# A 256-token transformer block on one core: index queries, index scores and attention trimmed to the causal part

## The chip, the cores and the metric

The kernel runs on one core of one Trainium2 chip. The metric is the device time of one execution in microseconds. The kernel before takes 1980.43 us, the median of 3 runs (1979.83 to 1983.59).

## What is computed

One block with sparse attention, a short convolution and a mixture of experts, for 256 tokens of width 2048, all in fp32. The change is in the sparse attention. Each query scores every key with 16 small index heads, keeps the 64 best keys among those at or before its own position (`k_top = min(256, 256 // 4)`), and attends to these alone:

```python
rel = relu(einsum('bqhd,bsd->bqhs', iqb, ik32) * IDX_DIM ** -0.5)
score = einsum('bqhs,bqh->bqs', rel, iwb * IDX_HEADS ** -0.5)
causal = key_pos[None, :] <= q_pos[:, None]
score = where(causal[None], score, neg)
_, sel = top_k(score, k_top)
...
valid = (sel <= q_pos[None, :, None])[:, :, None, None, :]
p = softmax(where(valid, logits, neg))
o = einsum('bqgrk,bqkgd->bqgrd', p, v_sel)
```

Queries 0 to 127 have no valid key beyond number 127, and queries 0 to 63 have at most 64 valid keys, so that all of them are selected whatever the scores are.

## The kernel before

Five engines run programs written by hand, with loops (`Fori`), and wait for one another on counting semaphores. `full[name]` counts how often a bank or buffer was filled, `free[name]` how often it was emptied; `filled(...)` and `emptied(...)` wait for them, and the table `PLAN` gives the counts of each phase. Weights stream through six slots of SBUF (w0 to w5, `weight_slots`), 2 MB each. SyncE issues all weight loads in a fixed order, and each waits until its slot is free (`claim`). PSUM has eight banks: A0, A1 (projections), L0, L1 (index scores and logits), T0, T1 (transposes), O (attention output), M (sums for the modulation rows).

The 256 tokens are held as the columns of `hT` (line 760: 16 chunks of 128 features by 256 tokens). Where queries lie on partitions there are two halves h of 128 queries, h = 0 for the first. The stages near the change:

- *Index stage* (TensorE lines 845 to 856, two loop iterations of two units b). A unit is one 2 MB slot of index-query weights. TensorE makes two projections (`project`, line 753, into A0 and A1, for all 256 tokens: 16 matmuls of 128 weights columns and 256 moving columns each), ScalarE copies them to `qs` (line 538), and for each of the two and each half TensorE multiplies them with `ikd`, which holds the index keys twice on the diagonal, so that 512 columns are the scores of two heads for 256 keys (line 855). ScalarE applies ReLU into `rel` (line 543) and VectorE adds both heads, weighted, to `score` (line 1273). VectorE frees the L bank (line 1271) when it takes up the buffer `rel`.
- *Top-k* (VectorE lines 1287 to 1295): adds the causal mask, then eight rounds of MAX8 and MATCH_REPLACE8 for each half over 256 keys, then a compare and a scaling leave the additive mask `amask`, which is 0 for a selected key and -3e38 for another.
- *Attention loop* (TensorE lines 859 to 925, four iterations i, one for each key/value head). TensorE makes eight projections: two for queries, six for the convolution branch. Between them stand `logits(n)` (line 864), `turn(n)` (four transposes of the probabilities, line 872) and `values(n)` (line 882), for n = 0 to 3, where n % 2 is the half of queries and n // 2 a pair of heads. VectorE masks and takes maxima (`masked`, lines 1316 to 1322), ScalarE exponentiates (line 560), VectorE normalises, ScalarE copies the transposes to `pT` (line 580). In the same loop VectorE computes four units of modulation weights per iteration (`modulation`, 16 steps over a slot, lines 1210 and 1212) and TensorE sums each over partitions with a matrix of ones (`spread_sum`, lines 897 and 899); the matmul of line 897 also frees the slot. `mod_row` (line 1305) takes the sum and frees the bank M.
- *Gate stage* (line 945 on): needs the slot w2 with the output weights of both branches first (line 950). VectorE frees w2 after the last projection of the loop (line 1370).

TensorE's order within an iteration of the attention loop, from the code:

```python
block_of(3, 0, 0); block_of(3, 0, 1); staged(0)
block_of(0, 1, 0); staged(1); logits(0); logits(1)
spread_sum(0); block_of(0, 1, 1); spread_sum(1)
block_of(1, 2, 0); logits(2); logits(3); spread_sum(2)
block_of(1, 2, 1); block_of(2, 3, 0); turn(0); turn(1)
block_of(2, 3, 1); values(0); values(1)
turn(2); turn(3); spread_sum(3); values(2); values(3)
```

VectorE's order is: modulation twice, `masked(0)`, `masked(1)`, `mod_row` twice, modulation, convolution, `masked(2)`, `masked(3)`, `normalise(0)`, `normalise(1)`, `mod_row`, convolution, `normalise(2)`, `normalise(3)`, modulation, `mod_row`. In the first iteration the first modulation stands behind the top-k.

## Time and profile before

| | |
|---|---|
| median of 3 runs | 1980.43 us |
| profiled execution | 1985.24 us |
| its span | 1983.4 us |
| mean granted TensorE clock | 0.963 |
| busy: TensorE matmul, VectorE, ScalarE, GpSimd | 94%, 35%, 21%, 12% |
| mean HBM traffic over the span | 315 GB/s |

Times in the profile are microseconds from the start of the span. A clock of 1.00 is 2.4 GHz, 0.50 is 1.2 GHz. PE is TensorE's matmul, PEld its weight load, which overlaps the matmuls; DVE is VectorE, ACT ScalarE. The length of a group in a timeline runs to the modelled end of its last matmul, which overlaps the next one's start; the pitch between matmuls comes from the starts. What stands in brackets is the idle time before and what ended it. An fp32 matmul leaves two records.

### The profile page before, as it was taken

The numbers are of one execution on the slowest core, as the hardware profiler recorded it, in microseconds if no ns is written. First come the engines' busy times: TensorE is split into PE (matmuls) and PEld (weight loads), VectorE is DVE, ScalarE is ACT, GpSimd is POOL, SyncE is SP. The second block draws the span as 40 slices with busy tenths as digits, with TensorE's granted clock in tenths as the row PEclk, the third lists the DMA queues.
The fourth block names the chain that finished last, engine by engine and source line by source line (L and its number), as shares of the span: only waits on it lengthen the run. The fifth ranks groups of instructions, "written<-read, shape, count | busy, mean of one in ns | idle before, by whom it ended". The sixth has DMA issues, their size and how long they took to land.

```text
span 1983.4 us, 26579 instructions
## 1 busy us (share of the span) xinstructions
PE 1863.6 (94%) x9971; PEld 1093.8 (55%) x9971; DVE 689.6 (35%) x1341; ACT 420.5 (21%) x598; POOL 246.5 (12%) x125
## 2 busy tenths in 40 slices
PE   4599989999899999998699999999999999999995
PEld 0187678888899999797433333333333333333331
DVE  0011586686434434334542222222222222222223
ACT  1001111111332332433111211211112112112111
POOL 1000000000555555474000000000000000000000
PEclk7789999999899999999599999999999999999997
DMA  9934568784766766795489999999999999999991
GB/s 398 406 107 149 190 212 290 225 279 153 247 203 217 257 203 213 242 291 195 202 362 424 425 414 417 422 415 417 420 414 419 419 415 418 417 415 423 415 397 43
DMA packets 230585, 624.31 MB, mean 315 GB/s; under 512 B 10240, under 2 KB 186392, under 8 KB 187032
## 3 DMA queue, kind: packets, MB, share of 16 engines
q1 hardware_dynamic: 228784, 619.34, 81.8%
q10 hardware_dynamic: 1772, 4.59, 0.6%
q8 instruction: 17, 0.28, 0.1%
q14 instruction: 12, 0.10, 0.0%
HBM read 621.80 MB, written 2.10 MB: 315 GB/s over the span
## 4 chain that ended last, share of the span: by engine, by line
PE 86%; DMA 6%; DVE 5%; ACT 1%; issue 1%; DVEq 0%; SPq 0%; ACTq 0%
PE bank_A L1113 22%; PE bank_T L1099 11%; PE bank_A L760 11%; PE bank_L L1065 6%; PE bank_L L950 6%; DMA weight_slots<-in_w_ada 5%; PE bank_OM L1088 4%; PE bank_A L966 3%; PE bank_A L967 3%; PE bank_A L965 3%; PE bank_T L1088 3%; DVE ada_acc L1212 2%; PE bank_L L1074 2%; PE bank_A L1127 1%; PE bank_A L1019 1%
## 5 line engine op out<-in xcount | busy, mean ns | idle before, releaser
L1113 PE MATMUL bank_A<-weight_slots,region_m 128*64 128x512 f32 x2048 | 452.0, 594 | 1.2 <-ACT region_m L708 1.2
L1113 PEld LDWEIGHTS bank_A<-weight_slots,region_m 128*64 128x64 f32 x2048 | 144.2, 137 | 299.1 <-issue 299.1
L760 PE MATMUL bank_A<-region_a,weight_slots 128*128 128x256 f32 x1344 | 300.6, 385 | 2.3 <-DVE region_a L1240 2.3
L760 PEld LDWEIGHTS bank_A<-region_a,weight_slots 128*128 128x128 f32 x1344 | 258.0, 193 | 40.9 <-issue 5.7
L1099 PE MATMUL bank_T<-weight_slots,region_m 128*64 128x512 f32 x1024 | 232.3, 595 | 1.5 <-DVE region_m L1635 1.5
L1619 DVE TENSOR_TENSOR x_resid<-x_resid,bank_OM 128x512 f32<-128x512 f32 x130 | 83.5, 684 | 398.5 <-PE bank_OM L1088 398.5
L1212 DVE SCALAR_TENSOR_TENSOR ada_acc<-weight_slots,c_T,ada_acc 128x256 f32<-128x256 f32 x360 | 188.7, 524 | 12.9
L446 POOL TENSOR_TENSOR weights_low<-weight_slots,weights_high 128x1024 fp32r<-128x1024 f32 x64 | 157.7, 2474 | 200.7 <-ACT weights_high L592 198.9
L1639 DVE TENSOR_TENSOR region_m<-bank_T,probs_T 128x1024 f32<-128x1024 f32 x32 | 39.2, 1224 | 333.0 <-PE bank_T L1099 333.0
L965 PE MATMUL bank_A<-h_high,weights_high 128*128 128x256 f32 x512 | 147.8, 289 | 0.0
L966 PE MATMUL bank_A<-h_low,weights_high 128*128 128x256 f32 x512 | 144.8, 283 | 0.0
L967 PE MATMUL bank_A<-h_high,weights_low 128*128 128x256 f32 x512 | 144.8, 283 | 0.0
L1099 PEld LDWEIGHTS bank_T<-weight_slots,region_m 128*64 128x64 f32 x1024 | 70.6, 137 | 134.3 <-issue 132.6
L712 ACT ACTIVATE region_m<-bank_A 128x512 f32<-128x512 f32 x32 | 19.1, 597 | 543.7 <-PE bank_A L1113 543.7
L1065 PE MATMUL bank_L<-region_h,region_m 128*64 128x512 f32 x528 | 123.4, 610 | 1.1 <-DVE region_m L1464 1.1
L950 PE MATMUL bank_L<-region_b,weight_slots 128*128 128x256 f32 x512 | 115.7, 385 | 7.4 <-DMA weight_slots<-in_w_b_out 7.4
L950 PEld LDWEIGHTS bank_L<-region_b,weight_slots 128*128 128x128 f32 x512 | 97.8, 194 | 20.7 <-issue 7.6
L966 PEld LDWEIGHTS bank_A<-h_low,weights_high 128*128 128x128 f32 x512 | 98.2, 192 | 0.4
L965 PEld LDWEIGHTS bank_A<-h_high,weights_high 128*128 128x128 f32 x512 | 98.2, 192 | 0.4
L967 PEld LDWEIGHTS bank_A<-h_high,weights_low 128*128 128x128 f32 x512 | 98.2, 192 | 0.0
L592 ACT ACTIVATE weights_high<-weight_slots 128x1024 fp32r<-128x1024 f32 x64 | 66.5, 1053 | 119.8 <-PE bank_A L967 88.9
L783 PE MATMUL bank_OM<-weight_slots,c_T 128*32 128x512 f32 x256 | 46.5, 868 | 47.9 <-DMA weight_slots<-in_w_ada 35.2
(290 smaller groups left out, 1831.6 us busy)
## 6 DMA issues: line engine op xcount, KB each, us to landing
weight_slots<-in_w_e_gate SPq DMA_DIRECT2D x128, 1024.0 KB, 9.4
weight_slots<-in_w_e_up SPq DMA_DIRECT2D x128, 1024.0 KB, 11.5
weight_slots<-in_w_e_down SPq DMA_DIRECT2D x64, 2048.0 KB, 9.1
weight_slots<-in_w_ada SPq DMA_DIRECT2D x48, 2048.0 KB, 9.5
weight_slots<-in_w_in SPq DMA_DIRECT2D x38, 2048.0 KB, 13.5
weight_slots<-in_w_o SPq DMA_DIRECT2D x8, 2048.0 KB, 11.1
weight_slots<-in_w_a_up SPq DMA_DIRECT2D x16, 512.0 KB, 4.1
weight_slots<-in_w_b_out SPq DMA_DIRECT2D x8, 1024.0 KB, 8.1
```

Source lines behind the costliest of these rows:

```text
L446: g.tensor_tensor(ringL[:, m % 4], half_block(m), ringH[:, m % 4].bitcast(F32), ALU.subtract)\
L760: last = mm(bank[name][:, 0:S], w[:, k, j * P:(j + 1) * P], hT[:, k, :], start=(k == 0), stop=(k == KC - 1))
L950: last = mm(bank[name][:, 0:S], w[:, 8 * half + q, j * P:(j + 1) * P], src[:, q, :], start=(q == 0), stop=(q == 7))
L965: mm(o, wh, hH[:, k, :], start=(k == 0), stop=False)
L966: mm(o, wh, hL[:, k, :], start=False, stop=False)
L967: last = mm(o, wl, hH[:, k, :], start=False, stop=(k == KC - 1))
L1065: last = mm(pairL[g * TILE:(g + 1) * TILE, q * 512:(q + 1) * 512], pg[:, h, :], RH[:, at:at + 512], start=(h == 0), stop=(h == HALVES - 1) ...
L1088: mm(bank[banks[g]], pt[rows, h * P:(h + 1) * P], ysb[rows, q * 512:(q + 1) * 512], start=True, stop=True).then_inc(cmb_done, 1)
L1099: last = mm(pairT[g * TILE:(g + 1) * TILE, q * 512:(q + 1) * 512], actT[:, js, :], w[:, j, g, q * 512:(q + 1) * 512], start=(js == 0), sto ...
L1113: last = mm(A0[g * TILE:(g + 1) * TILE, :], hsel[:, ks % HC, ks // HC, :], w[:, g, k, :], start=(ks == 0), stop=(ks == KC - 1), skip_group ...
L1212: ins = v.scalar_tensor_tensor(out=dst, in0=w[:, k - k0, :], scalar=cs, in1=dst, op0=ALU.mult, op1=ALU.add)
L1619: v.tensor_tensor(o, o, bank[banks[n // 2 % len(banks)][g]], ALU.add).then_inc(add_done, 1)
```

## The change

The first half's work is cut to what the causal mask leaves. `PART` gives the rows and keys of each half: rows 64 to 127 and 128 keys for the first, all rows and 256 keys for the second. The projections of index queries leave out tokens 0 to 63; their rows of `amask` stay the causal mask. In the attention loop the first half (n = 0 and n = 2) has 128 keys: its logits have 256 columns for 512, `turn` makes two transposes for four, and `values` two matmuls for four. The key and value projections, all other projections, the loads and the order of the engines' programs stay. In the top-k the loop variable `r` is renamed `turn`, as `r` now names rows.

```diff
--- before.py
+++ after.py
 
 SLOTS = 6
 ROUNDS = (("O", "M"), ("T0", "T1"))
+PART = ((slice(TOPK, P), P), (slice(0, P), S))
 ENDS = (("O", "M"), ("T0", "T1"), ("A0", "A1"), ("L0", "L1"))
 
 
                         filled(act, f"A{j}", "idx", i, b)
                         if j == 1:
                             act.sem_inc(slot_free[f"w{1 + b}"], 1)
-                        a.activation(qs[:, j, :], bank[f"A{j}"][:, 0:S], ACT.Copy).then_inc(full[f"qs{j}"], 1)
+                        a.activation(qs[:, j, TOPK:], bank[f"A{j}"][:, TOPK:S], ACT.Copy).then_inc(full[f"qs{j}"], 1)
                     for j in range(2):
                         for h in range(HALVES):
                             filled(act, f"L{h}", "idx", i, 2 * b + j)
                             emptied(act, f"rel{h}", "idx", i, 2 * b + j)
-                            a.activation(rel[:, h, :], bank[f"L{h}"], ACT.Relu).then_inc(full[f"rel{h}"], 1)
+                            r, n = PART[h]
+                            a.activation(rel[r, h, 0:2 * n], bank[f"L{h}"][r, 0:2 * n], ACT.Relu)\
+                                .then_inc(full[f"rel{h}"], 1)
 
 
             with act.Fori(0, KV) as i:
 
                     act.wait_ge(lg_ready, i * 4 + n + 1)
                     for h in range(2):
-                        a.activation(pb[:, n, h * S:(h + 1) * S], pb[:, n, h * S:(h + 1) * S], ACT.Exp,
+                        keys = (n % 2 + 1) * P
+                        o = pb[:, n, h * keys:(h + 1) * keys]
+                        a.activation(o, o, ACT.Exp,
                                      bias=st[:, 8 + 2 * n + h:9 + 2 * n + h],
                                      accum_out=st[:, 16 + 2 * n + h:17 + 2 * n + h]).then_inc(exp_ready, 1)
 
                     filled(act, f"T{n % 2}", "main", i, n // 2)
                     if n >= 2:
                         act.wait_ge(pv_done, i * 2 + n - 1)
-                    a.activation(pT[:, n % 2, :], bank[f"T{n % 2}"], ACT.Copy).then_inc(full[f"pT{n % 2}"], 1)
+                    used = 2 * (n % 2 + 1) * P
+                    a.activation(pT[:, n % 2, 0:used], bank[f"T{n % 2}"][:, 0:used], ACT.Copy)\
+                        .then_inc(full[f"pT{n % 2}"], 1)
                 filled(act, "O", "main", i)
                 act.sem_inc(free["vst"], 1)
                 a.activation(RB[:, bass.ds(i * 512, 512)], bank["O"], ACT.Copy).then_inc(free["O"], 1)
             def unit(n):
                 return W[:, n, :].rearrange("p (k n) -> p k n", k=KC)
 
-            def project(name, phase, i, pos, n, j, first=False):
+            def project(name, phase, i, pos, n, j, first=False, t0=0):
 
                 emptied(pe, name, phase, i, pos)
                 w = unit(n)
                 for k in range(KC):
                     if first:
                         pe.wait_ge(h_ready, k + 1)
-                    last = mm(bank[name][:, 0:S], w[:, k, j * P:(j + 1) * P], hT[:, k, :],
+                    last = mm(bank[name][:, t0:S], w[:, k, j * P:(j + 1) * P], hT[:, k, t0:],
                               start=(k == 0), stop=(k == KC - 1))
                 return last
 
                 for b in range(2):
                     slot(1 + b, "idx", i)
                     for j in range(2):
-                        project(f"A{j}", "idx", i, b, 1 + b, j).then_inc(full[f"A{j}"], 1)
+                        project(f"A{j}", "idx", i, b, 1 + b, j, t0=TOPK).then_inc(full[f"A{j}"], 1)
                     for j in range(2):
                         filled(pe, f"qs{j}", "idx", i, b)
                         pe.sem_inc(free[f"A{j}"], 1)
                         for h in range(HALVES):
                             emptied(pe, f"L{h}", "idx", i, 2 * b + j)
-                            last = mm(bank[f"L{h}"], qs[:, j, h * P:(h + 1) * P], ikd[:, :], start=True, stop=True)
+                            if h == 0:
+                                last = mm(bank["L0"][TOPK:P, 0:S], qs[:, j, TOPK:P],
+                                          ikd[:, :].rearrange("p (a s) -> p a s", a=2)[:, :, 0:P],
+                                          start=True, stop=True)
+                            else:
+                                last = mm(bank["L1"], qs[:, j, P:], ikd[:, :], start=True, stop=True)
                             last.then_inc(full[f"L{h}"], 1)
 
             pe.wait_ge(kd_ready, 2)
 
                     j, h = n // 2, n % 2
                     emptied(pe, f"L{n % 2}", "main", i, n // 2)
-                    mm(bank[f"L{n % 2}"], qs[:, j, h * P:(h + 1) * P], RH[:, bass.ds(i * 512, 512)],
+                    keys = RH[:, bass.ds(i * 512, 512)].rearrange("p (a s) -> p a s", a=2)[:, :, 0:(h + 1) * P]
+                    mm(bank[f"L{n % 2}"][:, 0:2 * (h + 1) * P], qs[:, j, h * P:(h + 1) * P], keys,
                        start=True, stop=True).then_inc(full[f"L{n % 2}"], 1)
 
                 def turn(n):
 
                     filled(pe, f"pb{n}", "main", i)
                     emptied(pe, f"T{n % 2}", "main", i, n // 2)
-                    for q in range(4):
+                    for q in range(2 + 2 * (n % 2)):
                         last = nc.tensor.transpose(bank[f"T{n % 2}"][:, q * P:(q + 1) * P],
                                                    pb[:, n, q * P:(q + 1) * P], ident[:, :])
                     last.then_inc(full[f"T{n % 2}"], 1)
                     j, h = n // 2, n % 2
                     filled(pe, f"pT{n % 2}", "main", i, n // 2)
                     pe.sem_inc(free[f"T{n % 2}"], 1)
-                    for s in range(HALVES):
+                    for s in range(h + 1):
                         for a in range(2):
+                            at = ((h + 1) * a + s) * P
                             last = mm(bank["O"][a * HEAD:(a + 1) * HEAD, j * S + h * P:j * S + (h + 1) * P],
-                                      vst[:, s, :], pT[:, n % 2, (2 * a + s) * P:(2 * a + s + 1) * P],
-                                      start=(s == 0), stop=(s == HALVES - 1), skip_group_check=True)
-                            if a == 1 and s == 0:
+                                      vst[:, s, :], pT[:, n % 2, at:at + P],
+                                      start=(s == 0), stop=(s == h), skip_group_check=True)
+                            if a == h and s == 0:
                                 last.then_inc(free[f"pb{n}"], 1)
                     if n == 3:
                         last.then_inc(full["O"], 1)
                         for h in range(HALVES):
                             filled(dve, f"rel{h}", "idx", i, 2 * b + j)
                             dve.sem_inc(free[f"L{h}"], 1)
+                            r, n = PART[h]
                             for a in range(2):
                                 ins = v.scalar_tensor_tensor(
-                                    out=score[:, h, :], in0=rel[:, h, a * S:(a + 1) * S],
-                                    scalar=iw[:, h, bass.ds(i * 8 + 4 * b + 2 * j + a, 1)],
-                                    in1=score[:, h, :], op0=ALU.mult, op1=ALU.add)
+                                    out=score[r, h, 0:n], in0=rel[r, h, a * n:(a + 1) * n],
+                                    scalar=iw[r, h, bass.ds(i * 8 + 4 * b + 2 * j + a, 1)],
+                                    in1=score[r, h, 0:n], op0=ALU.mult, op1=ALU.add)
                                 if a == 0:
                                     link(ins)
                                 else:
 
             enter("topk")
             for h in range(HALVES):
-                link(v.tensor_tensor(work[:, h, :], score[:, h, :], amask[:, h, :], ALU.add))
-            for r in range(TOPK // 8):
+                r, n = PART[h]
+                link(v.tensor_tensor(work[r, h, 0:n], score[r, h, 0:n], amask[r, h, 0:n], ALU.add))
+            for turn in range(TOPK // 8):
                 for h in range(HALVES):
-                    cur = work if r == 0 else score
-                    link(v.max(st[:, 8 + 8 * h:16 + 8 * h], cur[:, h, :]))
-                    link(v.match_replace(score[:, h, :], st[:, 8 + 8 * h:16 + 8 * h], cur[:, h, :], NEG))
+                    r, n = PART[h]
+                    cur = work if turn == 0 else score
+                    link(v.max(st[r, 8 + 8 * h:16 + 8 * h], cur[r, h, 0:n]))
+                    link(v.match_replace(score[r, h, 0:n], st[r, 8 + 8 * h:16 + 8 * h], cur[r, h, 0:n], NEG))
             for h in range(HALVES):
-                link(v.tensor_tensor(work[:, h, :], work[:, h, :], score[:, h, :], ALU.is_equal))
-                link(v.tensor_scalar(amask[:, h, :], work[:, h, :], NEG, None, ALU.mult))
+                r, n = PART[h]
+                link(v.tensor_tensor(work[r, h, 0:n], work[r, h, 0:n], score[r, h, 0:n], ALU.is_equal))
+                link(v.tensor_scalar(amask[r, h, 0:n], work[r, h, 0:n], NEG, None, ALU.mult))
             leave("topk")
 
             def modulation(n, b, phase, i, pos=None):
                     h = n % 2
                     filled(dve, f"L{n % 2}", "main", i, n // 2)
                     emptied(dve, f"pb{n}", "main", i)
-                    p3 = pb[:, n, :].rearrange("p (a s) -> p a s", a=2)
-                    v.scalar_tensor_tensor(out=p3, in0=bank[f"L{n % 2}"].rearrange("p (a s) -> p a s", a=2),
+                    keys = (h + 1) * P
+                    p3 = pb[:, n, 0:2 * keys].rearrange("p (a s) -> p a s", a=2)
+                    v.scalar_tensor_tensor(out=p3,
+                                           in0=bank[f"L{n % 2}"][:, 0:2 * keys].rearrange("p (a s) -> p a s", a=2),
                                            scalar=HEAD ** -0.5,
-                                           in1=amask[:, h, :].unsqueeze(1).to_broadcast([P, 2, S]),
+                                           in1=amask[:, h, 0:keys].unsqueeze(1).to_broadcast([P, 2, keys]),
                                            op0=ALU.mult, op1=ALU.add).then_inc(free[f"L{n % 2}"], 1)
                     dve.wait_ge(free[f"L{n % 2}"], before(f"L{n % 2}", "main", i, n // 2) + 2)
                     link(v.tensor_reduce(st[:, 24 + 2 * n:26 + 2 * n], p3, AX, ALU.max))
                     dve.wait_ge(exp_ready, i * 8 + 2 * n + 2)
                     link(v.reciprocal(st[:, 24 + 2 * n:26 + 2 * n], st[:, 16 + 2 * n:18 + 2 * n]))
                     for a in range(2):
-                        o = pb[:, n, a * S:(a + 1) * S]
+                        keys = (n % 2 + 1) * P
+                        o = pb[:, n, a * keys:(a + 1) * keys]
                         last = v.tensor_scalar(o, o, st[:, 24 + 2 * n + a:25 + 2 * n + a], None, ALU.mult)
                     last.then_inc(full[f"pb{n}"], 1)
```

## Rows read from the trace of the kernel before

**Rows 1.** The page, part 4: the chain that ended last, by line, shares of the span

```profile
PE bank_A L1113 22%; PE bank_T L1099 11%; PE bank_A L760 11%; PE bank_L L1065 6%; PE bank_L L950 6%; DMA weight_slots<-in_w_ada 5%; PE bank_OM L1088 4%; PE bank_A L966 3%; PE bank_A L967 3%; PE bank_A L965 3%; PE bank_T L1088 3%; DVE ada_acc L1212 2%; PE bank_L L1074 2%; PE bank_A L1127 1%; PE bank_A L1019 1%
```

**Rows 2.** Windows: length, busy (records) of PE, PEld, DVE, ACT, POOL; PEclk, DMA share, GB/s

```profile
146.00:222.00 76.00, 74.94 (x295) 57.20 (x296) 14.08 (x30) 12.52 (x24) 0.00 (x0) 0.96 0.65 205
...
243.00:263.00 20.00, 10.43 (x41) 8.16 (x40) 18.31 (x39) 1.95 (x7) 0.00 (x0) 0.83 0.32 105
263.00:297.00 34.00, 33.86 (x178) 28.61 (x178) 25.96 (x62) 4.63 (x15) 0.00 (x0) 1.00 0.77 248
1000.00:1983.00 983.00, 960.88 (x4514) 339.70 (x4510) 251.85 (x488) 189.51 (x227) 0.00 (x0) 0.99 0.96 397
```

**Rows 3.** Timeline of TensorE, index stage: start, length, line, count, idle time before and releaser

```profile
185.21 13.98 PE L760 MATMUL bank_A<-region_a,weight_slots 128*128 128x256 f32 x64
199.02 2.97 PE L855 MATMUL bank_L<-ik_diag,q_stage 128*128 128x512 f32 x6
202.25 1.13 PE L855 MATMUL bank_L<-ik_diag,q_stage 128*128 128x512 f32 x2 [0.26 <-DVEq L1271]
203.22 13.98 PE L760 MATMUL bank_A<-region_a,weight_slots 128*128 128x256 f32 x64
```

**Rows 4.** Window within L839; weight loads of L897 (busy, mean ns); timeline of TensorE, L897 and L899

```profile
138.00:142.00 4.00, 4.00 (x38) 4.00 (x37) 0.00 (x0) 0.00 (x0) 0.00 (x0) 1.00 0.01 4
...
L897 PEld LDWEIGHTS bank_OM<-ada_acc,ones 128*128 128x128 f32 x32 | 5.5, 197 | 17.7 <-issue 14.9 <-DVE mod_rows L1305 2.6
...
327.88 0.38 PE L897 MATMUL bank_OM<-ada_acc,ones 128*128 128x128 f32 x2
328.10 0.39 PE L899 MATMUL bank_OM<-ada_acc,ones 128*128 128x128 f32 x2
```

**Rows 5.** Timeline of ScalarE, index stage

```profile
199.31 0.38 ACT L538 ACTIVATE q_stage<-bank_A 128x256 f32<-128x256 f32 x1 [6.61 <-PE bank_A L760]
200.16 0.60 ACT L543 ACTIVATE region_h<-bank_L 128x512 f32<-128x512 f32 x1 [0.47 <-PE bank_L L855]
```

**Rows 6.** Timeline of VectorE: index scores, top-k, first mask step

```profile
203.89 1.11 DVE L1273 SCALAR_TENSOR_TENSOR region_h<-region_h,idx_w 128x256 f32<-128x256 f32 x2 [0.27 <-DVE region_h L1273]
...
225.31 0.43 DVE L1291 MAX8 stats<-region_h 128x8 f32<-128x256 f32 x1
...
225.85 0.41 DVE L1292 MATCH_REPLACE8 region_h<-stats,region_h 128x256 f32<-128x256 f32 x1
...
241.06 0.42 DVE L1294 TENSOR_TENSOR region_h<-region_h 128x256 f32<-128x256 f32 x1
...
258.98 0.68 DVE L1316 SCALAR_TENSOR_TENSOR region_h<-bank_L,attn_mask 128x512 f32<-128x512 f32 x1
```

**Rows 7.** Timeline of TensorE, first iteration of the attention loop

```profile
251.12 0.79 PE L897 MATMUL bank_OM<-ada_acc,ones 128*128 128x128 f32 x2 [7.39 <-DVE ada_acc L1212]
...
262.63 0.49 PE L897 MATMUL bank_OM<-ada_acc,ones 128*128 128x128 f32 x2 [2.18 <-DVE mod_rows L1305]
```

**Rows 8.** Chain of waits in order of time, attention loop; timeline of TensorE, its third `spread_sum`

```profile
286.63 0.87 PE bank_T L872 x8
...
294.41 1.02 PE bank_OM L882 x16
...
318.97 1.72 PE bank_L L864 x4
321.07 8.35 DMA weight_slots<-in_w_ada
...
337.75 0.48 PE L897 MATMUL bank_OM<-ada_acc,ones 128*128 128x128 f32 x2 [0.64 <-DVE ada_acc L1212]
```

**Rows 9.** Timeline of TensorE, first matmuls of the gate stage

```profile
502.23 9.63 PE L950 MATMUL bank_L<-region_b,weight_slots 128*128 128x256 f32 x32 [7.38 <-DMA weight_slots<-in_w_b_out]
```

**Rows 10.** Windows at the lower clock: end of L839, around the gate stage's start

```profile
142.00:146.00 4.00, 4.00 (x21) 4.00 (x21) 0.00 (x0) 0.00 (x0) 0.00 (x0) 0.50 0.00 0
497.00:507.00 10.00, 4.77 (x11) 3.88 (x12) 7.15 (x4) 4.33 (x5) 5.33 (x2) 0.50 1.09 354
```

## The prediction

> **What bounds the kernel now.** I read the page first for its chain of waits: of the lines of this change only L760, the projections, has a share to speak of, 11%, with both loops in it [rows 1]. The windows by stage come next [rows 2]. From 146 to 222 us (index queries and scores) TensorE is busy 74.94 of 76 us. Then VectorE runs the top-k while TensorE works ahead with the first projections of the attention loop. From 243 to 263 TensorE is busy only 10.43 of 20 us while VectorE is busy 18.31. In the rest of the attention loop TensorE is busy nearly all the time (33.86 of 34 us from 263 on). From 1000 us on the DMA engines are the bound (share 0.96), but SyncE starts the expert loads only after the "spread2" stage, so whatever is gained before that moves the whole expert stage earlier. Last, the timelines of TensorE and VectorE say which wait ends last in each of these places.
>
> **Index projections, on the path.** Eight calls of `project` stream 192 columns for 256. Two of them are 64 matmul records (an fp32 matmul is recorded as two, and each call has 16), from 185.21 to 199.02 us: 13.81 / 64 = 215.8 ns a record [rows 3], which is 256 columns twice at 2.4 GHz (213.3 ns) and 2.5 ns. With 192 columns that law gives 162.5 ns. 8 x 32 records x 53.3 ns = **13.65 us**. What could keep it: each record needs a weight load of 128 columns, which the change leaves alone. Its price is bounded by two rows. With 16 moving columns (L839) 38 records pass in 4 us, 105 ns each, at a granted clock of 1.00 [rows 4]; with 128 moving columns (L897, L899) a pair takes 0.22 us, 110 ns each, which is again 2 x 128 / 2.4 + 2.5 [rows 4]. So the load hides under a 128-column stream and must hide under 192. The mean length of one load record, 197 ns [rows 4], is no floor, since the loads of L897 have it at that pitch of 110. If it were one, the saving would be 256 x 18.8 = 4.8 us; that is the lower bound. The Trainium skill ("TensorE: Matmul & The Clock Gate", section "Back-to-back issue gap") has a rule that speaks against this edit: in streams of load and matmul pairs the spacing is set by both, about 81 ns at 128 columns and 131 ns at 512. By that slope, as an estimate from the page, 64 columns are worth 8.3 ns a pass, and 512 passes save 4.3 us.
>
> **Index scores.** Per unit the eight records of L855 take 199.02 to 203.22 = 4.20 us [rows 3]. L0 now streams 256 columns for 512 and its ReLU takes 0.38 for 0.60 us (a 128x256 against a 128x512 copy on ScalarE [rows 5]), so VectorE starts 0.43 + 0.22 = 0.65 us sooner. TensorE's last matmul of the unit waits until VectorE takes up `rel1` [rows 3], which comes after one L0 group: two steps of 128 elements less, 0.27 us. 0.65 + 0.27 = 0.92 us for each of the first three units, **2.76 us**. In the fourth, TensorE runs ahead anyway and VectorE is the chain: it starts 0.65 sooner and two of its four groups (1.38 us each [rows 6]) are 0.27 shorter: **1.19 us**.
>
> **Top-k, on VectorE, on the path.** Half 0 works on 128 keys for 256 (64 partitions for 128 change nothing by themselves). VectorE's 512-element mask step takes 0.68 us, a 256-element tensor-tensor 0.42 us [rows 6]: 0.26 us for 256 elements, so 0.133 us for 128. MAX8 (0.43) and MATCH_REPLACE8 (0.41) [rows 6] have no shorter row; between nothing saved and half their time saved I take the 0.133: at that rate 256 elements leave them a fixed 0.15 us, as they leave the tensor-tensor of 0.42. Eight of each, one add and one compare, 18 x 0.133, and 0.07 for the tensor-scalar (taken at half of that) = **2.47 us** (bounds 0.3 and 3.7). The modulation after it keeps its length.
>
> **First iteration of the attention loop.** TensorE waits 7.39 us for the first modulation and 2.18 us for `mod_row` [rows 7]; both end with VectorE, so VectorE's chain counts and the 0.43 us off `logits(0)` do not. `masked(0)` loses 0.27 twice (L1316, L1321): **0.53 us**. Up to the second `spread_sum` the gain is 13.65 + 2.76 + 1.19 + 2.47 + 0.53 = **20.60 us**. TensorE's first wait shrinks to about 5.1 us (it is 0.92 + 0.43 us early with its own work, VectorE 3.66 us); its second is 1.7 us if the projection between them starts at the lower clock, and 3.4 us if not.
>
> **The rest of the loop.** Per iteration: `logits(0)` has half of 0.86 us (four records in 1.72 us [rows 8]): 0.43. `logits(2)` is hidden: the third `spread_sum` already waits 0.64 us for the modulation, and that waits for a DMA issued after the first `spread_sum` [rows 8]; a shorter `logits(2)` makes the wait about 1.07. `turn(0)`: two of eight transposes in 0.87 us [rows 8], 0.22. `values(0)`: one of four pairs in 1.02 us [rows 8], 0.26. `turn(2)` and `values(2)` likewise, with the copies to `pT` on ScalarE between them shorter too: 0.50. Behind the third `spread_sum` that is 0.98 us. Iteration 0: 0.98; 1 and 2: 1.41 each; iteration 3: 0.43 + 0.22 = 0.65, since the gate stage waits for w2, whose slot is freed after the loop's last projection and whose load lands at 502.2; TensorE waits 7.38 us there [rows 9], and what `values` and the last `turn` save only makes that wait about 8.1. Sum 0.98 + 2.82 + 0.65 = **4.45 us**.
>
> **What moves and could collide.** Loads keep their order and only their times move. The last of the four index loads waits for a slot that is freed when the second projection pair ends (181.1) and is needed at 203.2 [rows 3]; a 2 MB load alone on the queue lands in 8.35 us [rows 8], which leaves over 12, and the shorter unit takes 4.3 of them. The loads behind it on SyncE are needed later still (w3 at 221.1). No queue is passed and no wait is added.
>
> **Sum.** 20.60 + 4.45 = **25.05 us**. The profiled execution took 1985.24 us (span 1983.4), 0.24% above the median 1980.43; against it the sum gives 1960.2, against the median **1955.4 us**. Unknown inside the forecast: the top-k price (+2.1, -1.2), and the clock at the gate stage. It was 0.50 from 497 to 507 us, 4.8 us of it after work had resumed [rows 9, 10], which costs half of that, 2.4 us; I let this shift by 1.2 either way. The forecast's own range is 1952.5 to 1959.
>
> **Rivals.** (a) *The weight load counts beside the columns.* Then the pitch is a line through 105 ns at 16 columns and 215.8 at 256, 186 ns at 192, and the projections save 7.6 us instead of 13.65: 1961.5 us. Worst, the 197 ns floor: 1964.2. Against it stands the 110 ns row at 128 columns, where such a line would want 157. (This is the rule of the Trainium skill's page "TensorE: Matmul & The Clock Gate", section "Back-to-back issue gap"; with its own slope the sum would be 1964.7. The rows at 128 and 256 columns do not agree with it.) (b) *The clock falls again in the first iteration.* The two waits of TensorE become more alike, about 5.1 and 1.7 to 3.4 us; if the granted clock is 0.50 once the attention loop is bound by TensorE again, a cold restart that VectorE hides today costs up to 3 us: 1958.4. Against: after today's 2.18 us wait the clock stays 1.00 [rows 2, 7]. (c) *VectorE's short instructions gain nothing*: 2.1 us of top-k and 1.9 of scores and mask (7 x 0.27) are gone: 1959.4. (d) *Slower: the index stage runs at the lower clock.* L839, streaming few columns beside full weight loads, brought the clock from 1.00 to 0.50 while TensorE had no idle time [rows 4, 10]. The trimmed projections stream less per load. If they too are answered with 0.50, the stage's remaining 52 us of TensorE work (8 x 5.2 and 4 x 2.6) take 104, and the kernel ends near 1980.4 - 25 + 52 = 2007 us. It decides once more than 25 us of that work run at half clock. Against it: L839 streamed a sixteenth of the columns; 192 columns fill 160 of 162.5 ns. (e) *The gain is taken back by a load* between the index stage and the end of the loop: within 0.2% only if over 21 us were lost, and no wait of that size has a cause here.
>
> **How the numbers follow.** About 0.2% (4 us) is what a measurement of this kernel can tell from no change. Forecast 72%, (a) 8%, (b) 8%, (c) 7%, (d) 3%, (e) 2%. The predicted time is the forecast's, 1955.4. The range from 1951.5 (forecast with the largest top-k and clock gain) to 1961.5 takes in (b), (c) and the nearer end of (a). Faster 0.95, same 0.02, slower 0.03.
>
> **What would show it.** L760 at 192 columns: two projections in 10.4 us (11.9 under (a)). The eight records of L855 in 3.3 us. From the first MAX8 to the last mask step 2.3 us less. TensorE's wait at the first L897 near 5.1 us, and clock 1.00 from 245 us on. Iterations of the attention loop 1.4 us shorter. The wait at L950 near 8.1 us, its start near 477 us for 502.2. The prediction is wrong if the pitch in the index stage is over 170 ns, if the clock there is below 0.90, or if a distance behind the gate stage's first matmul changes by over 2 us.

## The result, and the profile after

| | before | after |
|---|---|---|
| median (4 executions each) | 1982.01 us | 1962.55 us |
| lowest to highest | 1979.83 to 1986.38 | 1960.53 to 1965.42 |
| profiled execution, its span | 1985.24, 1983.4 | 1960.53, 1958.8 |
| mean granted clock in it | 0.963 | 0.968 |

The ratio is 0.9904 with the interval 0.9888 to 0.9920: 19.0 us less, between 15.9 and 22.2. The sum said 25.05. The two profiled executions lie 24.7 us apart, as the sum has it, and that agreement misleads: of before one of the slower executions was profiled, of after the fastest. What follows reads the profile by distances within the trace and takes times from many executions.

The windows of the changed kernel, where those of before were [rows 2]:

```profile
146.00:206.00 60.00, 59.38 (x303) 50.02 (x303) 12.56 (x31) 10.83 (x25) 0.00 (x0) 0.96 0.67 213
...
224.00:244.00 20.00, 13.62 (x54) 10.89 (x54) 17.85 (x39) 2.62 (x10) 0.00 (x0) 0.83 0.32 105
244.00:277.00 33.00, 32.43 (x170) 27.53 (x170) 25.25 (x63) 3.91 (x12) 0.00 (x0) 1.00 0.80 255
```

The index stage is 16 us shorter. Behind it (224 to 244, formerly 243 to 263) VectorE is the busy engine as before, 17.85 of 20 us for 18.31; TensorE, which waits less there, is busy 13.62 us for 10.43. TensorE's timeline in the index stage, for [rows 3]:

```profile
176.85 10.56 PE L767 MATMUL bank_A<-region_a,weight_slots 128*128 128x192 f32 x64
187.34 0.65 PE L863 MATMUL bank_L<-ik_diag,q_stage 128*64 128x256 f32 x2
187.92 1.13 PE L867 MATMUL bank_L<-ik_diag,q_stage 128*128 128x512 f32 x2
188.98 0.65 PE L863 MATMUL bank_L<-ik_diag,q_stage 128*64 128x256 f32 x2
189.78 1.13 PE L867 MATMUL bank_L<-ik_diag,q_stage 128*128 128x512 f32 x2 [0.15 <-DVEq L1285]
190.74 10.56 PE L767 MATMUL bank_A<-region_a,weight_slots 128*128 128x192 f32 x64
```

Two projections now take 176.85 to 187.34, 10.49 / 64 = 163.9 ns a record; 162.5 was forecast. The unit's score matmuls take 3.40 us for 4.20, where 3.28 was forecast. L0 with 64 weight columns (line 863) takes 187.34 to 187.92, 0.58 us for two records of 256 columns that would stream in 0.43 (two passes each at 2.4 GHz), and L1 behind it 1.06 for 0.86. VectorE in the top-k and at the first mask step, for [rows 6]:

```profile
208.40 0.29 DVE L1308 MAX8 stats<-region_h 64x8 f32<-64x128 f32 x1
...
208.80 0.27 DVE L1309 MATCH_REPLACE8 region_h<-stats,region_h 64x128 f32<-64x128 f32 x1
...
223.03 0.29 DVE L1313 TENSOR_SCALAR attn_mask<-region_h 128x256 f32<-128x256 f32 x1
...
239.70 0.42 DVE L1335 SCALAR_TENSOR_TENSOR region_h<-bank_L,attn_mask 128x256 f32<-128x256 f32 x1
```

MAX8 over 128 keys takes 0.29 us for 0.43, MATCH_REPLACE8 0.27 for 0.41: 0.14 each, where 0.133 had been assumed. The top-k stretch from the first MAX8 to the last mask step is 208.40 to 223.32, 14.92 us; in the kernel before it ran from 225.31 to 242.59, 17.28. TensorE in the attention loop, for [rows 7, 8], and the chain of waits in order of time:

```profile
231.84 0.79 PE L911 MATMUL bank_OM<-ada_acc,ones 128*128 128x128 f32 x2 [5.04 <-DVE ada_acc L1226]
...
232.85 8.63 PE L767 MATMUL bank_A<-region_a,weight_slots 128*128 128x256 f32 x32
242.82 0.49 PE L911 MATMUL bank_OM<-ada_acc,ones 128*128 128x128 f32 x2 [1.33 <-DVE mod_rows L1323]
...
298.20 1.45 PE L877 MATMUL bank_L<-region_h,q_stage 128*128 x4
...
316.52 0.48 PE L911 MATMUL bank_OM<-ada_acc,ones 128*128 128x128 f32 x2 [0.87 <-DVE ada_acc L1226]
...
362.59 1.45 PE L877 MATMUL bank_L<-region_h,q_stage 128*128 x4
```

```profile
266.82 0.65 PE bank_T L885 x6
...
274.38 0.81 PE bank_OM L896 x12
...
298.36 1.29 PE bank_L L877 x4
```

The wait for the first modulation is 5.04 us (5.1 forecast), the second 1.33 (1.7, with the projection between them at the lower clock: 8.63 us). The third `spread_sum` of the second iteration waits 0.87 us for 0.64: here half of what `logits(2)` saves disappears, 0.23 of 0.43 us. The first transposes take 0.65 for 0.87, the first values 0.81 for 1.02, the logits 1.29 for 1.72. An iteration (298.20 to 362.59) takes 64.39 us; before it was 65.63 (318.81 to 384.44). The gate stage, for [rows 9]:

```profile
478.72 8.66 PE L964 MATMUL bank_L<-region_b,weight_slots 128*128 128x256 f32 x32 [8.13 <-DMA weight_slots<-in_w_b_out]
```

Its wait is 8.13 us (8.1 forecast). From the first index projection to this matmul it was 146.19 to 502.23 = 356.04 us; now it is 147.38 to 478.72 = 331.34. That is 24.70 us less, 0.35 from the sum. Part of that closeness is chance, since this distance differs between traces of one kernel: 356.04, 354.63 and 353.87 us for the kernel before (the last with idle matmuls in front, e10), and 330.41 to 331.91 for six traces of the changed kernel (e1, e6, e11, e12 and e13 beside this one). The means are 354.85 and 331.10, 23.75 us apart. So up to the gate stage 1.3 us are missing, and the larger part lies behind it. The first and last projection of the experts (the answer by line: the shortest, median and longest in ns, then the start of the first and of the last in us), before and after:

```profile
L1113 PE MATMUL bank_A<-weight_slots,region_m x2048: 592/592/644, 989.2 to 1939.3; 128*64 128x512 f32 x187
```

```profile
L1127 PE MATMUL bank_A<-weight_slots,region_m x2048: 592/592/644, 961.8 to 1911.8; 128*64 128x512 f32 x187
```

The expert stage takes 950 us in both. From the gate stage's first matmul to it there are 3.9 us less (487.0 and 483.1), and behind it 2.7 to 2.9 us more (44.1 and 47.0 from the rounded times). The first is in no part of the change, and the granted clock accounts for it. Behind the gate stage's first matmul the trace of before has a clock of 0.50 for about 5 us of its first matmuls, again from 811.0 to 814.4 and from 940.7 to 985.1; the changed kernel's has it for 3 us, at no time between 482 and 915, and from 915.3 to 956.3. That is some 9 us less at half clock. The short stretch around 800 us is in all five traces of kernels with the old index stage and top-k, and in three of the eleven with a shorter one (e12, e13, e14; e13 has it and e6, the same kernel, has not). So it goes with the execution; whether with the change too stays open. (Of 23 executions of the kernel before, the slowest took 1988.11 us at a mean clock of 0.962, the fastest but one 1979.45 at 0.970.) The second is a place in the trace. TensorE, last transposes of the expert loop and first matmul of the final combine, before:

```profile
1955.96 1.09 PE L1074 MATMUL bank_L<-ident,region_a 128*128 128x128 f32 x8 [1.12 <-ACT region_a L703]
1962.67 2.08 PE L1088 MATMUL bank_OM<-region_m,region_a 64*128 64x512 f32 x4 [5.61 <-issue]
```

and after:

```profile
1928.54 1.09 PE L1088 MATMUL bank_L<-ident,region_a 128*128 128x128 f32 x8 [1.12 <-ACT region_a L710]
1938.49 2.08 PE L1102 MATMUL bank_OM<-region_m,region_a 64*128 64x512 f32 x4 [8.85 <-issue]
```

Between them lies the overflow loop, seven turns that are all skipped. The bracket says that TensorE waited for no other engine ("issue"): 5.61 us before, 8.85 now.

The DMA queues tell what happens there. Queue q8 carries nothing but blocks of instructions, 16 KB each, 17 in the whole execution. Before, one is loaded in the 17 us ahead of the wait (at 1950.70, under running matmuls) and one in the wait (at 1958.24):

```profile
q8 instruction: 1, 0.02, 0.3%
```

```profile
q8 instruction: 1, 0.02, 1.5%
```

In the changed kernel none is loaded in the 24 us ahead of the wait and both are in it, one behind the other, at 1930.67 and 1934.11:

```profile
q8 instruction: 2, 0.03, 1.8%
```

So the longer wait has a second block to load, 3.4 us behind the first. That q8 loads TensorE's program is inferred from the experiments below: idle matmuls in front of that program bring its first block 5 us forward.

### The profile page after: what moved, and what is told of

Read it like the earlier page. It is cut to its first block, busy times and chain, and to the rows that moved or that the text cites. A ratio compares the mean times of both kernels' runs of the same rounds, so it can differ in the third digit from the quotient of the medians.

```text
span 1958.8 us, 26483 instructions
## 1 busy us (share of the span) xinstructions
PE 1833.9 (94%) x9923; PEld 1079.3 (55%) x9923; DVE 679.5 (35%) x1341; ACT 415.6 (21%) x598; POOL 246.9 (13%) x125
## 4 chain that ended last, share of the span: by engine, by line
PE 86%; DMA 6%; DVE 5%; issue 1%; ACT 1%; SPq 0%; DVEq 0%; ACTq 0%
PE bank_A L1127 23%; PE bank_T L1113 11%; PE bank_A L767 10%; PE bank_L L1079 6%; PE bank_L L964 6%; DMA weight_slots<-in_w_ada 6%; PE bank_OM L1102 4%; PE bank_A L980 3%; PE bank_A L981 3%; PE bank_A L979 3%; PE bank_T L1102 3%; DVE ada_acc L1226 2%; PE bank_L L1088 2%; PE bank_A L1141 1%; PE bank_A L1033 1%
## 5 line engine op out<-in xcount | busy, mean ns | idle before, releaser
L767 PE MATMUL bank_A<-region_a,weight_slots 128*128 128x256 f32 (+1 forms) x1344 | 285.9, 374 | 2.3 <-DVE region_a L1254 2.2
L767 PEld LDWEIGHTS bank_A<-region_a,weight_slots 128*128 128x128 f32 x1344 | 251.0, 193 | 34.3 <-issue 6.4
```

What stands on the lines that cost most here:

```text
L767: last = mm(bank[name][:, t0:S], w[:, k, j * P:(j + 1) * P], hT[:, k, t0:], start=(k == 0), stop=(k == KC - 1))
```

## Experiments

**The same kernel again, and before against itself.** No edit.

> The changed kernel once more. Theory A (the gain up to the gate stage is 25 us as worked out, and the shortfall of the measured median is spread between executions): the mean over five rounds is 23 to 26 us below the kernel before. Theory B (something behind the gate stage takes about 5 us back in most executions): again 19 to 20 us below. In both the distance from the first index projection to the first matmul of the gate stage is 331.3 us, 24.7 less than before.

> The kernel before against itself: shows how far two sets of executions of one program lie apart (both theories: within 0.1%), and gives a second trace of it. Theory A: the distance from the first index projection to the gate stage's first matmul is 356.0 us within 0.5 again. Theory C (the first trace had a slow index stage or loop by chance): it is about 351 us here.

The changed kernel: ratio 0.9898 (0.9881 to 0.9915), 20.2 us less. Before against itself: 1.0001 (0.9990 to 1.0011). The distance from the first index projection to the gate stage is 330.52 us in the changed kernel, and 354.63 in the kernel before, 1.4 less than in its first trace. Theory A, that the shortfall is only spread, falls: 25 us would be 0.9874, outside both intervals. Theory C explains those 1.4 us, not 5.

**The three parts alone.** The projections:

```diff
-                        project(f"A{j}", "idx", i, b, 1 + b, j)...
+                        project(f"A{j}", "idx", i, b, 1 + b, j, t0=TOPK)...
```

> Only the index projections are trimmed to 192 columns; scores, top-k and attention keep 256 keys (the first half's score rows 0 to 63 are left out, which changes no length). If the columns alone set the pitch: 13.7 us less than before. If the weight load counts beside them: 7.6. If the spread behind the gate stage hides it: less than 10.

Ratio 0.9924 (0.9908 to 0.9941): 15.1 us less. The columns alone set the pitch; with the weight load beside them it would have been 7.6. In its trace the L0 matmuls have 64 weight columns and still stream 512:

```profile
187.70 1.07 PE L859 MATMUL bank_L<-ik_diag,q_stage 128*64 128x512 f32 x2
188.71 1.12 PE L862 MATMUL bank_L<-ik_diag,q_stage 128*128 128x512 f32 x2
```

1.01 us for two records that stream in 0.86, and L1 behind them 1.05: going to and from the narrow weights costs 0.15 to 0.2 us a time. The first of these delays stands ahead of VectorE's chain in each unit, and it is about what the score matmuls above lack (3.40 for 3.28); that it is the cause is argued from these rows, not tested alone.

The attention loop alone (logits, masks, exponentials, transposes, values; nothing in the index stage or the top-k):

```diff
-                    for q in range(4):
+                    for q in range(2 + 2 * (n % 2)):
...
-                    for s in range(HALVES):
+                    for s in range(h + 1):
```

> Only the attention loop is trimmed. From my sum: 0.53 at the first mask and 4.45 in the rest of the loop, 5.0 us less than before. If a shorter loop is taken back at the gate stage: 2 us or less.

Ratio 1.0001 (0.9990 to 1.0011) over 12 executions: nothing gained of 5.0 us. This is the part whose gain is missing. Its trace has the long issue time:

```profile
1960.46 2.08 PE L1094 MATMUL bank_OM<-region_m,region_a 64*128 64x512 f32 x4 [8.60 <-issue]
```

The scores and the top-k alone (L0 with 256 columns, ReLU, VectorE's additions and top-k over `PART`):

```diff
+PART = ((slice(TOPK, P), P), (slice(0, P), S))
...
-                                out=score[:, h, :], in0=rel[:, h, a * S:(a + 1) * S],
+                                out=score[r, h, 0:n], in0=rel[r, h, a * n:(a + 1) * n],
```

> Only the first half's index scores and top-k are trimmed to 64 rows and 128 keys. My sum: 2.76 + 1.19 + 2.47 = 6.4 us less than before. If the three parts' measured gains add up to the whole (20.2): 5.0. Issue time at the end 5.6, as no matmul is taken out of the program.

Ratio 0.9967 (0.9955 to 0.9979): 6.5 us less, as my sum has it; the 5.0 that would fit the whole is inside the interval as well. Issue time 5.6 in this and in the projections' trace.

**Theory D: the place of the code.** Trimming the attention loop takes eight matmuls out of TensorE's program (four transposes, four for the values); the other two parts leave the count alone. If the long issue time comes from where the skipped loop's code now lies, eight matmuls put in front bring the short one back:

```diff
+            pe.wait_ge(const_ready, 1)
+            for _ in range(4):
+                nc.tensor.transpose(bank["T1"][0:8, 0:P], ident[:, 0:8], ident[:, :])
+            for _ in range(4):
+                mm(bank["T1"][:, 0:8], ident[:, :], ident[:, 0:8], start=True, stop=True)
             pe.wait_ge(cact_ready, 1)
```

> The attention-only kernel with eight tiny matmuls (4 transposes, 4 fp32) put at the very start of TensorE's program, where it waits for the first loads, so that its program has as many matmuls ahead of the expert loop as the kernel before (the trim takes out eight). Theory D (the 8.6 us of issue time ahead of the last combine, against 5.6 before, come from where the code lies, since eight instructions are gone): back to 5.6, and the time 3 us below e4_attention_only. Theory E (the longer issue time belongs to this execution's timing, not to the code's place): stays 8.6, no gain.

> The changed kernel with the same eight tiny matmuls at the start. Theory D: issue time ahead of the last combine 5.6 for 8.9, and about 3 us less than the changed kernel, near 1960. Theory E: no difference.

```profile
1958.79 2.08 PE L1099 MATMUL bank_OM<-region_m,region_a 64*128 64x512 f32 x4 [5.61 <-issue]
```

```profile
1928.38 1.09 PE L1093 MATMUL bank_L<-ident,region_a 128*128 128x128 f32 x8 [1.12 <-ACT region_a L710]
1935.10 2.08 PE L1107 MATMUL bank_OM<-region_m,region_a 64*128 64x512 f32 x4 [5.62 <-issue]
```

Both have 5.6 us again. The padded attention kernel is 0.9977 (0.9967 to 0.9987), 4.6 us less than before; the padded changed kernel 0.9876 (0.9861 to 0.9891), **24.6 us less than before**. Doing more work makes it 4 to 5 us faster. In both traces the last but one block on q8 is again loaded ahead of the wait (at 1946.61 and 1923.10) and only one within it.

The tiny matmuls could have helped by being run, not by their place. Two controls and the reverse case: the same eight behind the last combine (they wait for `fin_ready`), only the four transposes in front, and all eight in front of the kernel before.

```diff
                 combine(ENDS[r], r)
+            pe.wait_ge(fin_ready, 1)
+            for _ in range(4):
+                nc.tensor.transpose(bank["T1"][0:8, 0:P], ident[:, 0:8], ident[:, :])
...
```

> The changed kernel with the same eight tiny matmuls behind the last combine, where they shift no code ahead of it and TensorE has nothing left to do. Theory D: issue time 8.5 to 8.9, the time of the changed kernel. If it is the work and not the place that helped e6: near 1957.5.

> The changed kernel with only the four tiny transposes at the start. Theory D gives one of the two values, 5.6 or about 8.6 us of issue time, with the time to match (near 1958 or near 1963), and tells between which counts the step lies; a theory of gradual cost gives about 7.

> The kernel before with the eight tiny matmuls, so that its code lies eight matmuls further on than now. Theory D with a boundary that the trim crossed downwards: issue time 5.6, time as before within 0.1%. If any shift is harmful, 8.6 and 3 to 5 us more. If the tiny matmuls help by themselves (they are not there for their place), 5 us less than before.

```profile
1938.75 2.08 PE L1102 MATMUL bank_OM<-region_m,region_a 64*128 64x512 f32 x4 [8.49 <-issue]
```

```profile
1942.04 2.08 PE L1107 MATMUL bank_OM<-region_m,region_a 64*128 64x512 f32 x4 [8.68 <-issue]
```

```profile
1961.95 2.08 PE L1093 MATMUL bank_OM<-region_m,region_a 64*128 64x512 f32 x4 [5.61 <-issue]
```

At the end they do nothing: 8.49 us, ratio 0.9901 (0.9886 to 0.9917). Four in front do nothing either: 8.68 us, 0.9893 (0.9878 to 0.9908). So it is the place, and it is a step that lies between four and eight matmuls back, not a slope. The blocks on q8 agree in all sixteen traces: two are loaded within the wait in the six that have 8.5 to 8.9 us (the changed kernel twice, e4, e11, e12 and e8 below), one in the ten that have 5.6. The first block of the execution comes at 37.3 to 37.9 us in the six traces with eight matmuls in front (e5, e6, e9, e10, e13, e14), and at 42.3 to 43.0 in all others, e11 and e12 among them. The kernel before, padded, keeps its 5.61 us; its time is 1.0012 (1.0003 to 1.0022), slightly slower, and that 2.4 us I can't place in its trace.

**The padded kernel again, and the rest of the cost.** The traces show 2.9 to 3.2 us of issue time. The times show about 4.6: the four unpadded forms (ratios 0.9904, 0.9898, 0.9901, 0.9893) have a mean of 0.9899 against 0.9876, and the attention loop alone gives 1.0001 against 0.9977.

> The padded changed kernel (e6) again. If its 24.4 us gain was no luck of four executions: 23.5 to 25.5 us below before, and issue time 5.6. If what the place of the code costs is only the 3 us that the traces show: 22.5 to 23.5 below before, since the unpadded kernel is 20 below.

Ratio 0.9876 again (0.9859 to 0.9894), issue time 5.6. The gain of 24.6 us is no luck; some 1.5 us of what the code's place seems to cost is not in that bracket in the one execution of each kernel that was profiled, and stays open.

**Taking the gate stage's wait away.** The wait of 8.1 us ahead of line 964 is for a slot freed late. With the output weights in w3, free since the loop's last query projection, and the modulation's in w2:

```diff
-                claim("w2", "gate", i)
+                claim("w3", "gate", i)
...
-                    w = unit(2)
+                    w = unit(3)
...
-                modulation(3, 0, "gate", i)
+                modulation(2, 0, "gate", i)
```

> The changed kernel with the gate stage's output-weight load in slot w3, which is free 50 us earlier, and its modulation load in w2. The 8.1 us wait ahead of the gate stage's first matmuls goes; the next thing late is the split of hT into high and low parts (ScalarE, VectorE), about 3.5 us of wait ahead of the first gate block. Gain against the changed kernel 5 to 7 us: near 1957.

TensorE, the gate stage's first matmuls and first gate block, and VectorE's split of `hT`:

```profile
471.81 7.17 PE L964 MATMUL bank_L<-region_b,weight_slots 128*128 128x256 f32 x32 [1.30 <-ACT region_b L590]
485.91 0.58 PE L979 MATMUL bank_A<-h_high,weights_high 128*128 128x256 f32 x1 [6.93 <-DVE h_low L1400]
```

```profile
474.20 11.48 DVE L1400 TENSOR_TENSOR h_low<-region_a,h_high 128x1024 fp32r<-128x1024 f32 x4 [4.11 <-ACT h_high L609]
```

The wait has moved, not gone: 6.93 us ahead of the gate block, for `h_low`. VectorE's four steps take 11.48 us where the changed kernel has 7.16. Their shortest, median and longest, in ns, in the changed kernel and in this one:

```profile
L1400 DVE TENSOR_TENSOR h_low<-region_a,h_high x4: 1210/1404/3372, 474.3 to 480.2; 128x1024 fp32r<-128x1024 f32 x4
```

```profile
L1400 DVE TENSOR_TENSOR h_low<-region_a,h_high x4: 1617/3356/3384, 474.2 to 482.3; 128x1024 fp32r<-128x1024 f32 x4
```

A step takes 1.21 us with GpSimd idle and 3.36 beside it: the weights of w1 now arrive early too, and GpSimd splits them at the same time (four steps without a pause from 472.36 us on, for two before). The gate block starts at 485.9 for 487.0; the ratio is 0.9900 (0.9885 to 0.9915), as without the swap. The next kernel is padded, too, and holds ScalarE's next weight split, and with it GpSimd's, until VectorE is done:

```diff
                 a.activation(hH[:, 4 * q:4 * q + 4, :], hT[:, 4 * q:4 * q + 4, :], ACT.Copy).then_inc(hH_ready, 1)
+            act.wait_ge(hL_ready, 4)
```

> The padded changed kernel, the gate stage's slots swapped, and ScalarE holds its next weight split until VectorE's split of hT is done. Theory (e8 gained nothing since VectorE's split took 11.5 us for 7.2 while GpSimd worked beside it): VectorE's split takes 7.2 us again, the first gate block starts near 481.5 us for 487.0, and the time is 4 to 6 us below e6, near 1952. If the split is as slow with GpSimd's first two blocks alone: within 1.5 us of e6.

> The kernel of e9 again, beside e13. By the 5 us that its first gate block starts earlier in the trace it should lie 4 to 5 us below e13. By the medians so far it is 1 to 2 us.

```profile
480.35 0.46 PE L985 MATMUL bank_A<-h_high,weights_high 128*128 128x256 f32 x1 [2.79 <-DVE h_low L1406]
```

```profile
472.94 7.18 DVE L1406 TENSOR_TENSOR h_low<-region_a,h_high 128x1024 fp32r<-128x1024 f32 x4 [4.11 <-ACT h_high L609]
```

VectorE takes 7.18 us again and the first gate block starts at 480.35; measured from the first index projection it is 4 to 5 us earlier than in the padded kernel, in both traces. The times do not follow: 0.9871 (0.9856 to 0.9887) and 0.9878 (0.9862 to 0.9894) against 0.9876 twice. Where the 4 us go is only partly seen: in both traces the gate blocks take 292.1 us from the first to the last matmul for 290.7, and the clock is 0.50 for 3.4 us at their start, from 480.5 and 483.0 on. In the second trace the way from there to the experts is longer too, 186.9 us for 184.0 to 184.4. The rest stays open. The expectations of a gain, 5 to 7 us for the first of these kernels and 4 to 6 for the second, missed, and the padded changed kernel stays the best one shown, since the swap adds nothing that can be measured.

## Why the prediction was wrong

The forecast was 1955.4 us, its range ended at 1961.5, the measured median is 1962.55. Faster was right, the size was not: 19.0 us (15.9 to 22.2) for 25.05. Of the 7.15 us between the two medians 1.6 are the base, 1980.43 from three executions where four have 1982.01; on that base the range would end at 1963.1. So it is the gain that shows what was missed, and not the miss of the range by 1 us.

- *Index projections.* Right: 163.9 ns a record (162.5 forecast), and alone they are worth 15.1 us, with 13.65 inside the interval (11.7 to 18.2). Rival (a) would have given 186 ns and 7.6 us. It is the Trainium skill's rule ("TensorE: Matmul & The Clock Gate", "Back-to-back issue gap"), that weight load and matmul both set the spacing; the trace does not agree with it here.
- *Index scores.* 0.80 us a unit for 0.92. The cost of going between 64 and 128 weight columns was not in the sum.
- *Top-k.* 2.36 us shorter, as in the sum. Rival (c) is out. That the price fitted was partly luck: the 0.133 us was taken over from another instruction.
- *First iteration.* Waits of 5.04 and 1.33 us for 5.1 and 1.7. The clock is 1.00 from 244 us on, so rival (b) did not happen, and rival (d) neither.
- *Rest of the loop.* 1.24 us an iteration for 1.41, by two misses that partly cancel: `logits(2)` was only half hidden and gave 0.20 us, and the transposes and values behind it gave 0.62 for 0.98 (`turn(0)` and `values(0)` 0.45 as forecast, `turn(2)` and `values(2)` 0.18 for 0.50). The gate stage's wait is 8.13 for 8.1. Up to the gate stage 24.70 of 25.05 us in this pair of traces, 23.75 in the mean of all.
- *The step that failed* is "No queue is passed and no wait is added". The expert stage did move with what was gained ahead of it; the sum then took everything from there to the end as rigid, a term put at nothing without a look at it. It is not: the trim shortens TensorE's program by eight matmuls, and with its code that much further forward the way past the skipped overflow loop has two blocks of instructions to wait for instead of one and takes 8.5 to 8.9 us for 5.6. The kernel takes about 4.6 us more (a mean ratio of 0.9899 in four unpadded forms against 0.9876 twice), of which the traces show 3. With that term the sum is 20.4, and 1961.6 against the median of four executions of before.
- Rival (e) had the right shape, a gain taken back, and the wrong place and kind: it looked for a load of weights between the index stage and the loop's end.
- The prediction named a test for itself, a change of over 2 us in a distance behind the gate stage's first matmul. It fired twice: 3.9 us less up to the experts, which the granted clock accounts for, and 2.7 to 2.9 us more at the very end.

## What to carry to other kernels

When an edit changes how many instructions an engine's program has, look at where that engine jumps over code it doesn't run, and compare the "issue" time there before and after; idle instructions in front tell whether the place of the code costs anything (eight matmuls did here, four were too few), and the queue that loads instructions shows how many blocks the engine waited for. Split a change into its parts and time each: the parts' sum named the one whose gain was missing, which no single pair of traces did, as their difference agreed with the forecast by chance. A wait that one load causes may hide a second one just behind it, so work out what is late next before moving the load.

## What the runs showed of the hardware

- A skipped loop costs TensorE 5.6 or 8.5 to 8.9 us of issue time here, by where its code lies; the step is crossed between four and eight matmuls. With 5.6 us one 16 KB block of instructions is loaded within the wait, with 8.5 to 8.9 two, 3.1 to 3.5 us apart. The Trainium skill ("Runtime: NRT & Kernel Launch", section "Instruction fetch mechanics") says that a taken branch to code outside the part held on chip makes the engine wait for a fetch of it. The blocks on q8 agree with that in all sixteen traces.
- VectorE's 128x1024 subtraction with two inputs in SBUF took 1.21 us alone and 3.36 while GpSimd did the like beside it, and GpSimd's own step 2.4 us alone and 3.3 to 3.4 beside it. The Trainium skill ("SBUF — State Buffer", section "SBUF: two separate sides") says that the two engines share one pair of ports, which one holds for a whole instruction; the trace agrees in kind: 3.36 us is near the sum of the two lone times, 3.6.
- Matmuls with 64 weight columns between ones with 128 cost 0.15 to 0.2 us at each change beyond their columns.
- A record's pitch, two passes, is 110 ns at 128 columns, 163.9 at 192 and 215.8 at 256: the columns at 2.4 GHz and 2.5 to 4 ns, with the weight load of 128 columns hidden at each of the three.
- The granted clock is 0.50 for 3.4 us around 800 us in one execution of the padded changed kernel and not in another (e13 and e6). The 23 executions of the kernel before lie within 9 us.
